# Angle tables from TensorE products of split rows, a table swapped by DMA, and three history chunks built together

**Profiler page.** How to read it: one execution, slowest core, us unless ns; L and a number is a source line. 1 busy time by engine, 2 the same in 40 slices (tenths; PEclk the granted TensorE clock), 3 DMA queues, 4 the chain that set the end, 5 groups by cost and what they waited for, 6 DMA issues and landing times.

```text
span 1699.4 us, 27251 instructions; the slowest of 8 cores (1683.6 to 1699.4 us)
## 1 busy us (share of the span) xinstructions
PE 1589.1 (94%) x8368; PEld 762.6 (45%) x8368; DVE 1219.3 (72%) x3513; ACT 628.8 (37%) x829; POOL 364.0 (21%) x507
## 2 busy tenths in 40 slices
PE   2788989999998999799999999999999999999995
PEld 0344434555455556444444444444444444444432
DVE  6457779889766458545479987777876777777877
ACT  3766555455451224244354420144002420044212
POOL 5000007666300024745500000000000000000100
PEclk9899999999999999999999999999999999999998
DMA  9855334555672535376635555555555555555835
GB/s 159 150 99 98 53 69 93 112 124 128 124 126 51 118 88 125 59 117 198 106 56 86 89 85 89 87 88 88 87 87 87 88 87 87 87 88 87 134 65 198
DMA packets 48636, 171.92 MB, mean 101 GB/s; under 512 B 6320, under 2 KB 8816, under 8 KB 43376
## 3 DMA queue, kind: packets, MB, share of 16 engines
q0 software_dynamic: 30000, 125.78, 45.3%
q1 hardware_dynamic: 18496, 44.39, 8.5%
HBM read 278.32 MB, written 17.60 MB: 174 GB/s over the span
## 4 chain that ended last, share of the span: by engine, by line
PE 78%; DVE 7%; DMA 6%; POOL 3%; issue 3%; ACT 2%; SPq 1%; DVEq 0%; POOLq 0%; ACTq 0%
PE PA L1042 21%; PE PB L1042 20%; PE PA L724 18%; PE PA L925 4%; PE PA L766 3%; PE PA L730 3%; DMA arena<-w_hist 3%; DMA arena<-rowt 2%; PE PA L899 1%; PE PB L652 1%; DMA arena<-slabs 1%; POOL arena L549 1%; POOL arena L551 1%; DVE arena L1578 1%; DVE arena L1417 1%
## 5 line engine op out<-in xcount | busy, mean ns | idle before, releaser
L1042 PE MATMUL PA<-arena 128*128 128x512 bf16 x1792 | 394.4, 379 | 3.9 <-DMA arena<-slabs 2.3
L724 PE MATMUL PA<-arena 128*128 128x512 bf16 x1728 | 393.9, 382 | 0.5 <-ACT arena L1163 0.5
L1042 PE MATMUL PB<-arena 128*128 128x512 bf16 x1664 | 365.3, 379 | 2.2 <-DVE arena L1834 1.5
L1042 PEld LDWEIGHTS PA<-arena 128*128 128x128 bf16 x1792 | 175.1, 98 | 216.5 <-issue 7.2
L1578 DVE SCALAR_TENSOR_TENSOR arena<-PB,arena 128x128 bf16<-128x128 f32 x896 | 195.6, 285 | 87.6 <-PE PB L652 87.2
L1042 PEld LDWEIGHTS PB<-arena 128*128 128x128 bf16 x1664 | 162.7, 98 | 199.0 <-issue 3.2
L724 PEld LDWEIGHTS PA<-arena 128*128 128x128 bf16 x1728 | 165.5, 98 | 185.8 <-issue 6.6
L1954 DVE TENSOR_TENSOR arena<-arena,PA 128x512 f32<-128x512 f32 x184 | 119.2, 683 | 33.2 <-PE PA L1042 27.6
L1542 DVE TENSOR_TENSOR arena<-arena 128x2048 bf16<-128x2048 bf16 (+1 forms) x96 | 105.9, 1104 | 30.3 <-ACT arena L1148 22.7
L766 PE MATMUL PA<-arena 128*128 128x512 bf16 x512 | 117.4, 383 | 4.1 <-DVE arena L1600 4.1
L1148 ACT ACTIVATE arena<-arena 128x4096 bf16<-128x4096 bf16 x32 | 115.5, 3609 | 5.2 <-DMA arena<-w_hist 4.8
(11 more groups left out here) (258 smaller groups left out, 1971.9 us busy)
## 6 DMA issues: line engine op xcount, KB each, us to landing
arena<-slabs POOLq DMA_DIRECT2D x146, 512.0 KB, 5.2
arena<-xp POOLq DMA_DIRECT2D x31, 1024.0 KB, 10.8
arena<-w_uv POOLq DMA_DIRECT2D x4, 2048.0 KB, 17.1
arena<-xT SPq DMA_DIRECT2D x16, 512.0 KB, 14.5
yT<-arena SPq DMA_DIRECT2D x32, 256.0 KB, 2.8
tab<-arena SPq DMA_DIRECT2D x8, 768.0 KB, 11.6
arena<-tab SPq DMA_DIRECT2D x8, 768.0 KB, 5.6
arena<-w_hist POOLq DMA_DIRECT2D x4, 1024.0 KB, 31.4
```

The source lines that it names most:

```text
L724: i = e.matmul(bank[2 * (k % 2) + h], lhsT=xr[n % 4][:, 2048 * cc + 128 * kk:2048 * cc + 128 * kk + 128], rhs=Wssm[:, kk, 512 * h:512 * h ...
L1042: o = e.matmul(bank_of(u, m), lhsT=w_[:, i, :], rhs=X[:, i, :], start=(first and i == 0), stop=(i == 7), skip_group_check=not first)
```

**Timings so far.**

- time, median of 3 runs: 1703.49 us (1699.85 to 1740.33)
- time of the profiled execution: 1700.92 us
- its span (slowest core; cores 1683.6 to 1699.4): 1699.4 us
- TensorE busy: 1589.1 us (94%)
- VectorE / ScalarE / GpSimd busy: 1219.3 / 628.8 / 364.0 us
- TensorE busy in 0 to 60 us / 60 to 100 us / 100 to 200 us: 18.6 / 37.2 / 92.9 us
- products of the first two chunks end / of the third end: 64.3 / 71.2 us
- eviction of one chunk by ScalarE: 1.1 us
- longest TensorE wait between 200 and 250 us (ends at 246.5 us, on VectorE): 5.7 us

**Computes.**

```python
h = rmsnorm(x, norm_mix_g)
z_ssm, z_sgu = split(h @ w_in)                 # 1024 | 2048 columns
# s5: 64 groups x 16 channels, 64 complex states a group
dt = exp(log_dt); lam = a_re + i*a_im
a_bar = exp(lam * dt); b_bar = ((a_bar - 1) / lam) * b
states = scan(s[t] = a_bar * s[t-1] + b_bar @ u[t])
y = real(c @ states) + d * u ; y = gelu(y); a = y * sigmoid(y @ glu_w + glu_b)
x = x + concat(rmsnorm(a), rmsnorm(sgu(z_sgu))) @ w_out
x = x + relu(rmsnorm(x) @ w_up)**2 @ w_down
y = rmsnorm(x)
```

**Modification.**

- The angle rows are no longer sent to DRAM and spread by DMA. They lie on 80 partitions, are split into three bf16 parts (`split`; the high, middle and low part on partitions 0, 32 and 64 onwards), and a product with K=80 against a constant table (`ecst`) gives each set of 512 columns in PSUM (`eprod`): 18 products for nine sets of magnitudes (`L`) and angles (`T`), of which six stand before the stream and twelve in it. The ninth set makes the table `E8`, which came later before.
- `WB` is copied from `WT` by eight DMAs with the halves swapped; `wbp` and `wbe` are gone.
- The first three chunks are built together while the weights arrive, weight slice by weight slice; the third uses the banks of the table products. The second input tile is therefore requested with the weights. The input tiles have another order of columns, and the squares of the first two tiles are made in quarters.
- `DIRECT` goes from chunks' tiles (6, 7, 8) to (1, 7, 8, 10, 11, 12).

```diff
-        DIRECT = (6, 7, 8)
+        EM = [(v, i) for b in range(3) for v in "LT" for i in range(3 * b, 3 * b + 3)]
+        DIRECT = (1, 7, 8, 10, 11, 12)
+        KC = 3
...
-            e.wait_ge(s_gV, 2)
-            for r_ in range(2):
-                e.dma_start(out=rowt_d[r_], in_=hg[:, 4 + r_, :]).then_inc(s_row, 16)
-            e.wait_ge(s_row, 32)
-            def rows(i, set_, j):
-                for r_, sem in ((0, s_lrow[j]), (1, s_trow[j])):
-                    e.dma_start(out=set_[r_], in_=rowt_d[r_:r_ + 1, 8 * i:8 * i + 8, :].rearrange("o g q -> o (g q)").partition_broadcast(128).rearrange("p o f -> p (o f)")).then_inc(sem, 16)
-            e.wait_ge(s_w[3], 32)
-            for i in range(8):
-                if i >= 3:
-                    e.wait_ge(s_Eh, i - 2)
-                rows(i, esets[i % 3], i % 3)
+            for q in range(4):
+                if q < NWT // 4:
+                    e.wait_ge(s_WT, 4 * q + 4)
+                else:
+                    e.wait_ge(s_pc, 2 * (16 - NWT))
+                for h in range(2):
+                    e.dma_start(out=WB[64 * h:64 * h + 64, 16 * q:16 * q + 16], in_=WT[64 - 64 * h:128 - 64 * h, 16 * q:16 * q + 16]).then_inc(s_WB, 16)
+            e.wait_ge(s_E8, 1)
+            e.dma_start(out=E8_d[:, :], in_=E8).then_inc(s_spE, 16)
...
-            e.dma_start(out=cstb[:], in_=cstb_d[:, :]).then_inc(s_cstb, 16)
-            by_k = lambda ap: ap.rearrange("p (c k f) -> p c k f", c=2, k=16)
             for j in range(4):
-                e.dma_start(out=by_k(xr[0])[:, :, 4 * j:4 * j + 4, :], in_=by_k(xp_d[0])[:, :, 4 * j:4 * j + 4, :]).then_inc(s_w[j], 16)
+                if j == 0:
+                    e.dma_start(out=A(168, 1152)[0:80], in_=ecst_d[:, :]).then_inc(s_ecst, 16)
+                for n in range(2):
+                    e.dma_start(out=xr[n][:, 1024 * j:1024 * j + 1024], in_=xp_d[n, :, 1024 * j:1024 * j + 1024]).then_inc(s_x01[j], 16)
                 e.dma_start(out=Wssm[:, 4 * j:4 * j + 4, :], in_=wh_d[:, 4096 * j:4096 * j + 4096].rearrange("p (k c) -> p k c", k=4)).then_inc(s_w[j], 16)
+                if j == 0:
+                    e.dma_start(out=cstb[:], in_=cstb_d[:, :]).then_inc(s_cstb, 16)
...
+            def eprod(m):
+                v, i = EM[m]
+                if m == 0:
+                    e.wait_ge(s_ecst, 16)
+                    e.wait_ge(s_rows, 2)
+                elif m == 3:
+                    e.wait_ge(s_rows, 4)
+                if m >= 2:
+                    v_, i_ = EM[m - 2]
+                    e.wait_ge(s_ex if v_ == "L" else s_e1, i_ + 1)
+                e.matmul(bank[4 + m % 2], lhsT=ecst[:, i, :], rhs=(RL if v == "L" else RT)[0:80], start=True, stop=True).then_inc(s_em, 1)
+            EMID = {5: (10,), 8: (14, 15), 9: (16,)}
+            EEND = {3: (6, 7), 4: (8, 9), 5: (11,), 6: (12, 13), 9: (17,)}
+            for m in range(6):
+                eprod(m)
             e.wait_ge(s_cstb, 16)
             for k in range(64):
                 n, cc = divmod(k, 2)
                 if cc == 0 and k < 56:
-                    if n:
-                        e.wait_ge(s_xr[n % 4], 16 * (n // 4 + (n % 4 > 0)))
+                    if n > 1:
+                        e.wait_ge(s_xr[n % 4], tile_count(n))
                 if k == 56:
                     e.wait_ge(s_xr[0], 112)
-                    e.wait_ge(s_xr[1], 128)
+                    e.wait_ge(s_xr[1], 112)
                     e.wait_ge(s_x3, 16)
-                if k >= 2:
+                if k > KC:
                     e.wait_ge(s_zt, k - 1)
+                elif k == KC:
+                    e.wait_ge(s_zt, 2)
                 v0, v1 = vplan(k)
                 if k == 0:
+                    def slices(kks, chunks):
+                        for kk in kks:
+                            for c2 in chunks:
+                                for h in range(2):
+                                    i = e.matmul(bank[first_bank(c2) + h], lhsT=xr[c2 // 2][:, 256 * kk + 128 * (c2 % 2):256 * kk + 128 * (c2 % 2) + 128],
+                                                 rhs=Wssm[:, kk, 512 * h:512 * h + 512], start=(kk == 0), stop=(kk == 15))
+                                if kk == 15:
+                                    i.then_inc(s_z, 1)
                     for j in range(4):
-                        e.wait_ge(s_wsd, 4 * j + 4)
-                        for c2 in range(2):
-                            for h in range(2):
-                                for kk in range(4 * j, 4 * j + 4):
-                                    i = e.matmul(bank[2 * c2 + h], lhsT=xr[0][:, 2048 * c2 + 128 * kk:2048 * c2 + 128 * kk + 128],
-                                                 rhs=Wssm[:, kk, 512 * h:512 * h + 512], start=(kk == 0), stop=(kk == 15))
-                            if j == 3:
-                                i.then_inc(s_z, 1)
-                        if j == 2:
+                        e.wait_ge(s_x01[j], 32)
+                        if j == 3:
                             ssum(0)
-                if k < 2:
+                            ssum(1)
+                        if j == 1:
+                            e.wait_ge(s_e1, 3)
+                            slices(range(4), (2,))
+                        for kk in range(4 * j, 4 * j + 4):
+                            e.wait_ge(s_wsd, kk + 1)
+                            slices((kk,), (0, 1) if j == 0 else (0, 1, 2))
+                if k < KC:
                     continue
                 for h in range(2):
                     if k < 56:
                         for kk in range(16):
-                            i = e.matmul(bank[2 * (k % 2) + h], lhsT=xr[n % 4][:, 2048 * cc + 128 * kk:2048 * cc + 128 * kk + 128],
+                            i = e.matmul(bank[2 * (k % 2) + h], lhsT=xr[n % 4][:, 256 * kk + 128 * cc:256 * kk + 128 * cc + 128],
                                          rhs=Wssm[:, kk, 512 * h:512 * h + 512], start=(kk == 0), stop=(kk == 15))
                     else:
                         for kk in [0, 1, 2, 3, 4, 5, 6, 7, 12, 13, 14, 15, 8, 9, 10, 11]:
...
-                        if 5 <= k < 9:
-                            wbp(2 * k - 10)
+                        for m in EMID.get(k, ()):
+                            eprod(m)
...
-                if 5 <= k < 9:
-                    wbp(2 * k - 9)
+                for m in EEND.get(k, ()):
+                    if m == 6:
+                        e.wait_ge(s_zt, 3)
+                    eprod(m)
...
+            def eexp(i):
+                m = EM.index(("L", i))
+                e.wait_ge(s_em, m + 1)
+                if i < 3:
+                    e.wait_ge(s_rows, 4)
+                else:
+                    e.wait_ge(s_Eh, i - 2)
+                e.activation(out=esets[i % 3][0], in_=bank[4 + m % 2], func=AF.Exp).then_inc(s_ex, 1)
+            def trig(i):
+                a_, si_, co_ = esets[i % 3]
+                e.wait_ge(s_e1, i + 1)
+                e.activation(out=si_, in_=co_, func=AF.Sin, scale=TURN)
+                e.activation(out=co_, in_=co_, func=AF.Sin, scale=0.5 * TURN).then_inc(s_a, 1)
+                e.wait_ge(s_a, i + 1)
+                e.activation(out=co_, in_=co_, func=AF.Square, scale=SQ2).then_inc(s_eA, 1)
...
+            for v, (full, mid, R_) in enumerate(((lG, midL, RL), (tG, midT, RT))):
+                e.wait_ge(s_gV, v + 1)
+                e.activation(out=R_[32:48], in_=mid[32:48], func=AF.Copy).then_inc(s_rows, 1)
+                e.activation(out=R_[64:80], in_=full[64:80], func=AF.Copy).then_inc(s_rows, 1)
+            e.wait_ge(s_sV, 3)
+            e.activation(out=A(152, 1024, F32), in_=A(152, 1024, F32), func=AF.Sin, scale=TURN).then_inc(s_sA, 1)
+            for i in range(3):
+                eexp(i)
             e.wait_ge(s_cols, 16)
-            wscale(0)
-            wscale(1)
-            wscale(2)
-            square(0)
-            wscale(3)
+            for j in range(4):
+                e.wait_ge(s_x01[j], 32)
+                for n in range(2):
+                    i_ = e.activation(out=sqr[n][:, 1024 * j:1024 * j + 1024], in_=xr[n][:, 1024 * j:1024 * j + 1024], func=AF.Square)
+                    if j == 3:
+                        i_.then_inc(s_sq, 1)
+                wscale(j)
+                if j == 0:
+                    for i in range(3):
+                        trig(i)
             for n in range(28):
...
+            def split(full, mid, R_):
+                V(e.tensor_copy(out=R_[0:80], in_=full))
+                mine()
+                tt(full, full, R_[0:80], ALU.subtract)
+                mine()
+                V(e.tensor_copy(out=mid[0:80], in_=full))
+                mine()
+                e.tensor_tensor(out=full, in0=full, in1=mid[0:80], op=ALU.subtract).then_inc(s_gV, 1)
+            split(lG, midL, RL)
+            V(reduce_angle(tG, kG))
+            mine()
+            V(e.tensor_scalar(out=tG, in0=tG, scalar1=8.0, scalar2=None, op0=ALU.mult))
```

(151 more changed lines are left out.)

127 lines of the change are left out of this document (34 added, 93 removed).

**Effect.** The kernel now needs 1.4% less time.

The changed kernel takes 1679.16 us, median of 5 runs (1676.67 to 1681.39); the kernel before, in the runs beside it, 1704.91 us. The ratio is 0.9859, 95% interval 0.9836 to 0.9883, which is 24.0 us less (19.9 to 28.0). The times of the kernel before reached 1885 us in disturbed runs, and those are left out of the ratio.

A forecast was written before the change was run, and what follows sets the result against it. TensorE was taken to bound the kernel (94% busy), with idle time in the first 250 us; gains less costs summed to 13.7 us, nearly all on the path, giving 1690 us, range 1680 to 1701 us.

The forecast's parts named there:

- the 5.7 us wait at 246 us: TensorE's wait at 246 us: said to belong to the factors and to stay, so nothing was counted for it.
- the third chunk: Built during the waits for weights and scaling: three chunks done near 66.5 us instead of 71.2 us, 4.7 us won.
- the last weights: Loads at the start: 6 MB instead of 5 MB through the same queue, so the final weights land near 60 us.
- The wait for two evictions: Before the fourth chunk: TensorE must wait for two evictions of 1.1 us, about 1.5 us lost.
- the wait for the tree: TensorE's wait for VectorE's first tree of sums of squares: said to go, 2.0 us won.
- The swap: Sixteen TensorE products that swap the table go, 3.5 us, with their waits of 2.6 us.
- The late table at 168 us: TensorE's 3.3 us wait for a late table goes, with the slow product group behind it, 2.6 us.
- The slower side: ScalarE starts scaling late, TensorE takes 96 products at half clock: three chunks at 85 us, end at 1708 us.
- The joint stage: Chunks built together during the loads: three done near 66.5 us, where two had ended at 64.3 us.
- small waits: Smaller TensorE waits said to go, 1.5 us won.
- twelve table products: New table products inside TensorE's stream, said to cost 2.6 us.

**Why the time fell by more than was predicted.**

**The main cause.** The time fell by 24.0 us (ratio 0.9859), most of it because TensorE no longer waits, through VectorE, for the ninth angle table, and no longer makes the swapped table. Two parts were measured alone on the kernel before. Leaving out the sixteen broadcasts of the ninth table's rows saved 7.3 us (4.6 to 10.1). Replacing the swap products and their evictions by DMA copies saved 7.0 us (4.3 to 9.7). Together that is 14.3 of the 24.0 us, if the two add up, which no run tested. By place, the swapped table lies before the first product with the decay table (chunk 10). Between that and the first transposes (tile 12) TensorE's idle time fell from 11.6 to 2.8 us and the half-clock groups went; the stretch gives 14.3 us of the 20.9 us that the profiled cores are apart at the end of the history. In the new kernel the tables come out of PSUM, and no angle passes through DRAM.

**The step that failed: the 5.7 us wait at 246 us.** The prediction gave it to VectorE's work on the factors (tables of decay powers) and left it out of the sum ("belongs to the factors and stays"). VectorE was then waiting for the ninth table's angle rows. SyncE issued them by sixteen DMAs in 10.0 us, beginning only when the factors were done, since both use the same buffers. With the broadcasts left out, and the factors and the table's arithmetic in place, the wait vanished on all eight cores and 7.3 us (4.6 to 10.1) were won, about the wait plus the slow products behind it (5.7 + 1.8 us on the slowest core). In part the match is luck: on the other cores the wait was 3.9 to 5.3 us, two short waits (0.6 and 1.0 us) came in its place, and one of 0.9 to 1.6 us at 265 us went with it. The error was to stop at the releaser that the timeline of TensorE names, VectorE, and not to ask what VectorE had been doing. The chain of waits names the DMA. Putting three of the trees that add the squares back on VectorE moved the ratio from 0.9859 to 0.9863 only, so the lighter VectorE was not the reason.

**The step that seemed to come true and was worth nothing that can be told: the third chunk.** The prediction had three chunks ready at 66.5 us instead of 71.2 us and counted 4.7 - 1.5 = 3.2 us of it. They were ready at 63.7 us, even sooner. It had expected the last weights at 60 us; they landed at 54.1 us: 6 MB of inputs and weights were in by then, where 5 MB had taken until 50.9 us, and the additional constants are 0.6 MB and not 0.8 MB. ScalarE went from one quarter to the next without a wait and began to scale the last one at 55.5 us, and the squares, once 3.6 us in one piece ahead of that scaling, now lie between the quarters. The wait for two evictions came as said, 1.55 us. But with only two chunks built jointly the ratio is 0.9860, the same. What was won at 64 us was given back at 84 us, at the wait for the tree.

**The wait for the tree: sign wrong.** At 87 us in the kernel before, TensorE waits 2.0 us for VectorE's sums of squares of the third input tile, and the prediction let this wait go. It grew to 4.0 us and was followed by a half chunk at 1.2 GHz, 2.3 us more. In the changed kernel VectorE makes three sets of the decay table and all twelve of its pieces of `WT` first and begins the tree at 80.4 us, while the squares were ready at 70.2 us. (In the kernel before, VectorE had been kept from this tree by 5.7 us of waiting for broadcast rows, until 77.3 us. The rows went, and more work came ahead of the tree.) With that tree moved ahead of the last four pieces the wait was gone, the ratio fell to 0.9827, 5.5 us less again at the middle, and the history ended 5.7 us sooner. With two chunks built jointly there was no wait for the tree, so this wait is what most likely kept the third chunk from paying; two chunks against three with the tree moved in both were not run.

**The swap.** The sixteen products that swap the table and their waits were to save 3.5 + 2.6 = 6.1 us. Replaced by DMA copies alone they saved 7.0 us (4.3 to 9.7) by the ratio, so the step was right and the size fits; the eight cores' stage times in one execution show 2.9 us, and that gap is open.

**The late table at 168 us.** The prediction let TensorE's wait of 3.3 us for the last two sets of the decay table go, with 2.6 us of slow products. The trace after has neither, as VectorE makes their last step from 141.9 us on instead of 166.8 us; a wait of 2.0 us is left behind this work, so that 3.9 us of the 5.9 us came true. The broadcasts do not seem to have made it late: in the kernel before neither VectorE nor ScalarE waited for a row between 100 and 200 us. With only the order changed on that kernel 2.0 us of the wait stayed, and the gain of 2.6 us is within the measurement.

**The slower side.** The prediction saw a slower end if ScalarE, held back by the split of the rows, started scaling late and TensorE took its backlog at half clock. This did not occur: ScalarE did split the rows first, but was scaling at 30.6 us, and TensorE had the full clock from 50 to 80 us.

**The sum.** 13.7 us were predicted, 24.0 us measured. The profiled cores are 21.1 us apart, and their traces correct the sum so. The ninth table adds 7.5 us. The wait for the tree and the slow half chunk cost 4.0 + 2.3 us where the wait had cost 2.0 us; 4.3 us were lost where 2.0 us were to be won, which is 6.3 us worse. The late table leaves a wait of 2.0 us. The joint stage is 2.8 us better. This makes 13.7 + 7.5 - 6.3 - 2.0 + 2.8 = 15.7 us. Of the 5.4 us left, 1.2 us are the further wait on VectorE at 265 us, and 1.1 us are small waits (2.6 us of them went between 131 and 234 us, 1.5 us had been expected); the other 3 us were not taken apart. Up to the first product with the decay table the account closes: 7.5 us from the joint stage, less 1.55 us for the two evictions, plus 6.1 us for the swap, less 2.6 us for twelve table products and 4.3 us at the tree, is 5.2 us, and 5.1 us were measured.

**What to carry to other kernels.**

Follow a wait through the engine that ends it to what that engine itself waited for; the named releaser can be only the messenger, and here the sender was a row of small DMAs. Small broadcasts have a price in issue time on the queue that sends them (here 0.62 us each); a product of 80 rows with a constant table on TensorE replaces them at 0.22 us for 512 columns, with the result already spread over 128 partitions. Work moved into an idle stretch pays only if the next thing TensorE waits for also comes sooner, as the third chunk shows: look for that thing first, and move it too.

**What the runs showed of the hardware.**

- Sixteen DMAs of 32 KB took SyncE 9.99 us to issue, 0.62 us each (0.33 to 1.06 us), and the last one landed 2.0 us after the last issue. The Trainium skill, "DMA: Bandwidth & Descriptors", section "Rules for kernel authors", says that small transfers should be made into one and that below 64 KB one pays mostly overhead; the trace agrees.
- VectorE's products of 128x512 fp32 with both inputs in SBUF took 0.69 us, but 1.58 to 1.76 us in many cases between 41 and 60 us, just while GpSimd made its part of `WT` (41.0 to 59.4 us, 1.09 to 1.62 us each); the kernel before shows the same between 31 and 46 us. The Trainium skill, "SBUF — State Buffer", section "SBUF: two separate sides", describes one pair of ports that these two engines lock in turn for a whole instruction; the trace fits this, and no run here tested it. In the changed kernel ten of VectorE's instructions took the longer time, 9.5 us more in all by its timeline, and all ten stand ahead of the tree that TensorE waits 4.0 us for; whether the wait goes when they do not meet GpSimd's work was not tested either. The lines are of VectorE's timeline of the changed kernel, one in that stretch and one behind it.

```profile
58.18 1.76 DVE L1439 TENSOR_TENSOR arena<-arena 128x512 f32<-128x512 f32 x1
...
61.45 0.69 DVE L1439 TENSOR_TENSOR arena<-arena 128x512 f32<-128x512 f32 x1
```

- A TensorE wait of 2.00 us at 146 us in the changed kernel was followed by a half chunk at full clock (3.62 us), and one of 1.96 us at 168 us, in the kernel before with two sets moved, by 32 products of one column and then one of 5.30 us at a granted clock of 0.69 between 172 and 176 us. The length of the wait alone does not tell whether the clock falls.
